# Routing with early ranks, a shorter chain and TensorE fillers; low-rank products in turns; expert up products two blocks ahead

## The diff under test

- Ranks are computed in three parts: tiles 0 to 3 and tiles 4 to 6 as steps of the plan, tile 7 when its logits are there. The rank chain and the group chain are interleaved, and each instruction waits for its own operand only.
- Tile 7's normalisation is two instructions on ScalarE and four on VectorE, in two halves; its turn, copy and router product start on the first half.
- The chain to the slots loses the gates, which are computed after the token lists, and finds the block number by rounding in place of a comparison against 32 starts.
- TensorE gets products of the identity with constants (512 columns, result unused): 6 before tile 7's turn, 3 before the counts, 7 before the token lists, 5 after them.
- The low-rank products go round by output quarter in six banks instead of by kind in four; VectorE copies the gate's part. VectorE's first sigmoid then waits for the seventh of ScalarE's eight evacuations instead of the fourth of twelve.
- In the expert stage the gate of block b + 2, not b + 1, follows down product b; the turn of hidden rows b comes after up product b + 1. The first up product is split around the second turn of gathered rows.

```diff
+        def low_bank(what, q):
+
+            return bank[((0, 1, 2), (4, 5, 3))[q % 2][what]]
...
+        EARLY = [(0, 4), (4, NT - 1)]
+
+        IDLE = [6, 3, 7, 5]
...
-                add("act", ("nm", i), 2.0, ("st", i))
-                add("dve", ("gn", i), 1.15, ("nm", i))
-                add("pool", ("bs", i), 2.4, ("gn", i))
-                add("pe", ("ro", i), 0.9, ("bs", i), ("dr", NT - 1), ("rc", i - 1) if i else None)
+                last = i == NT - 1
+                add("act", ("nm", i), 0.6 if last else 2.0, ("st", i))
+                add("dve", ("gn", i), 2.9 if last else 1.15, ("nm", i))
+                if not last:
+                    add("pool", ("bs", i), 2.4, ("gn", i))
+                add("pe", ("ro", i), 0.9, ("gn" if last else "bs", i), ("dr", NT - 1), ("rc", i - 1) if i else None)
                 add("act", ("rc", i), 1.3, ("ro", i), ("rm", i - 1) if i else None)
                 add("pe", ("rm", i), 0.3, ("rc", i), ("re", i - 1) if i else None)
                 add("act", ("re", i), 0.2, ("rm", i))
+            for n, (lo, hi) in enumerate(EARLY):
+                add("dve", ("rs", n), 5.5, ("re", hi - 1))
...
             sp.wait_ge(S["ids_ready"], 1)
             for i in range(2):
                 sp.wait_ge(xg_in[i], 16)
+            sp.wait_ge(S["gates_done"], 1)
             load_down(4, 4)
...
-                    for a in range(12):
-                        what, j, half = a // 4, a // 2 % 2, a % 2
-                        act.wait_ge(S["aux_done"], a + 1)
-                        dst = (M01, M23, M67)[what][:, j, half * 512:(half + 1) * 512]
-                        if what < 2:
-                            A(dst, bank[a % 4], ACT.Exp, bias=stat[:, 2 * what + j:2 * what + j + 1], scale=-1.0).then_inc(S["aux_evac"], 1)
-                        else:
-                            A(dst, bank[a % 4], ACT.Copy).then_inc(S["aux_evac"], 1)
+                    for q in range(4):
+                        j, half = q // 2, q % 2
+                        for what in range(2):
+                            act.wait_ge(S["low_done"], 3 * q + what + 1)
+                            dst = (M01, M23)[what][:, j, half * 512:(half + 1) * 512]
+                            A(dst, low_bank(what, q), ACT.Exp, bias=stat[:, 2 * what + j:2 * what + j + 1], scale=-1.0).then_inc(S["aux_evac"], 1)
...
+                elif step == "nm" and which[0] == NT - 1:
+
+                    _, var, _, rstd = fin_stat(NT - 1)
+                    act.wait_ge(S["ln_stat"], NT)
+                    A(rstd, var, ACT.Ln, bias=small[:, 34:35]).then_inc(S["achain"], 1)
+                    links[0] += 1
+                    act.wait_ge(S["achain"], links[0])
+                    A(rstd, rstd, ACT.Exp, scale=-0.5).then_inc(S["ln_norm"], 1)
...
-            v.wait_ge(S["aux_evac"], 4)
+            for q in range(4):
+                v.wait_ge(S["low_done"], 3 * q + 3)
+                V.tensor_copy(M67[:, q // 2, q % 2 * 512:(q % 2 + 1) * 512], low_bank(2, q)).then_inc(S["gate_copied"], 1)
+            v.wait_ge(S["aux_evac"], 7)
             link(sigmoid(M01))
...
+            def route_select(lo, hi):
+
+                n = hi - lo
...
+                v.wait_ge(S["rl_ev"], hi)
+                need(mark(TS(rl[:, tiles_], rl[:, tiles_], 1.0, None, ALU.add)))
+                need(mark(V.reciprocal(a, rl[:, tiles_])))
+                need(mark(TT(sel[:, tiles_], a, rbias[:, :].unsqueeze(1).to_broadcast([P, n, NE]), ALU.add)))
...
+                need(g_at)
+                TT(g, t[0], t[2], ALU.max)
+                TT(t[4], t[0], t[2], ALU.min)
+                g_at = mark(TT(t[5], t[1], t[3], ALU.max))
+                r_at = add_rank(1)
...
+                need(g_at)
+                g_at = mark(TT(order, order, top.unsqueeze(2).to_broadcast([P, n, EPG]), ALU.is_equal))
+                need(g_at)
+                TT(rank, rank, gfirst[:, groups].unsqueeze(2).to_broadcast([P, EPG * n, EPG]), ALU.mult).then_inc(S["route_sel"], 1)
...
+                        _, _, minus, rstd = fin_stat(NT - 1)
+                        v.wait_ge(S["ln_norm"], NT)
+                        for c in range(2):
+                            h_ = slice(c * 512, (c + 1) * 512)
+                            part = x1[:, NT - 1, h_]
+                            link(STT(part, part, minus, gb[:, 0, h_], ALU.add, ALU.mult))
+                            last = STT(part, part, rstd, gb[:, 1, h_], ALU.mult, ALU.add)
+                            if c == 0:
+                                last.then_inc(S["x1_half"], 1)
+                                v.wait_ge(S["x1_ready"], NT - 1)
+                        last.then_inc(S["x1_ready"], 1)
+                elif step == "rs":
+                    route_select(*EARLY[which[0]])
...
+            route_select(NT - 1, NT)
+            v.wait_ge(S["route_sel"], len(EARLY) + 1)
...
-            for s, w in enumerate((hi, lo)):
-                link(TT(tmp, pos, w.unsqueeze(2).to_broadcast([P, NT, NE]), ALU.is_equal))
-                link(TT(tmp, tmp, cmb, ALU.mult))
-                link(V.tensor_reduce(gates[:, s, :], tmp, AX.X, ALU.add))
-                link(TT(gates[:, s, :], gates[:, s, :], den, ALU.mult))
-                link(TS(w, w, -1.0, None, ALU.add))
-                V.tensor_copy(slots[:, s, :], w)
-
-            both = rt2[:, 400:416]
-            link(TS(blk, both, 1.0 / P, None, ALU.mult))
-            starts_before = blk_hot.rearrange("p s i b -> p (s i) b")
-            link(TT(starts_before, blk.unsqueeze(2).to_broadcast([P, 2 * NT, NBP]), small[:, 0:NBP].unsqueeze(1).to_broadcast([P, 2 * NT, NBP]), ALU.is_ge))
-            link(V.tensor_reduce(blk, starts_before, AX.X, ALU.add))
-            link(TS(blk, blk, -1.0, None, ALU.add))
-            link(STT(place, blk, -float(P), both, ALU.mult, ALU.add))
...
+            both, slotf = rt2[:, 400:416], rt2[:, 304:320]
+            hi, lo = both[:, 0:NT], both[:, NT:]
+            h_at = mark(V.tensor_reduce(hi, pos, AX.X, ALU.max))
+            need(mark(V.tensor_reduce(lo, pos, AX.X, ALU.add)))
+            need(mark(TT(lo, lo, hi, ALU.subtract)))
+            need(mark(TS(slotf, both, -1.0, None, ALU.add)))
...
+            b_at = mark(TS(blk, slotf, 1.0 / P, -0.5 + 0.5 / P, ALU.mult, ALU.add))
+            V.tensor_copy(slots.rearrange("p s i -> p (s i)"), slotf)
+            need(b_at)
+            need(mark(TS(blk, blk, 12582912.0, None, ALU.add)))
+            need(mark(TS(blk, blk, -12582912.0, None, ALU.add)))
+            need(mark(STT(place, blk, -float(P), slotf, ALU.mult, ALU.add)))
...
             V.tensor_copy(ids[:, :], ef).then_inc(S["ids_ready"], 1)
+
+            need(mark(TT(cmb, aff, rk, ALU.mult)))
+            d_at = mark(V.tensor_reduce(den, cmb, AX.X, ALU.add))
+            for s, w in enumerate((hi, lo)):
+                need(mark(TT(tmp, pos, w.unsqueeze(2).to_broadcast([P, NT, NE]), ALU.is_equal)))
+                need(mark(TT(tmp, tmp, cmb, ALU.mult)))
+                need(mark(V.tensor_reduce(gates[:, s, :], tmp, AX.X, ALU.add)))
+            need(mark(V.reciprocal(den, den)))
+            for s in range(2):
+                last = TT(gates[:, s, :], gates[:, s, :], den, ALU.mult)
+            last.then_inc(S["gates_done"], 1)
...
+            def low_rank(q):
+                j, half = q // 2, q % 2
+                if q >= 2:
+                    pe.wait_ge(S["aux_evac"], 2 * q - 2)
+                    pe.wait_ge(S["gate_copied"], q - 1)
+                for what, (lo, hi) in enumerate(((0, 32), (32, 64), (64, 128))):
+                    MM(low_bank(what, q), low_up[lo:hi, j * P:(j + 1) * P], rw[lo:hi, 6, 1 + half * 512:1 + (half + 1) * 512], start=True, stop=True).then_inc(S["low_done"], 1)
...
+            def idle_products(n):
+
+                for _ in range(n):
+                    MM(bank[3], C(IDENT), cst[:, 0:4, :].rearrange("p a c -> p (a c)"), start=True, stop=True)
+
             def turn_x1(i):
-                pe.wait_ge(S["x1_ready"], i + 1)
+                if i == NT - 1:
+                    idle_products(IDLE[0])
+                last_tile = i == NT - 1
+                if last_tile:
+                    pe.wait_ge(S["x1_half"], 1)
+                else:
+                    pe.wait_ge(S["x1_ready"], i + 1)
                 pe.wait_ge(S["at_evac"], NI // 2)
                 pe.wait_ge(S["da_rstd"], NT)
                 if i >= 1:
                     pe.wait_ge(S["x1_tev"], i)
-                for k in range(KD):
-                    last = turn(bank[4 + k // 4][:, (k % 4) * P:(k % 4 + 1) * P], x1[:, i, k * P:(k + 1) * P])
+                for c in range(2):
+                    if last_tile and c == 1:
+                        pe.wait_ge(S["x1_ready"], NT)
+                    for k in range(4 * c, 4 * c + 4):
+                        last = turn(bank[4 + c][:, (k % 4) * P:(k % 4 + 1) * P], x1[:, i, k * P:(k + 1) * P])
+                    if last_tile and c == 0:
```

(103 more changed lines are left out.)

179 lines of the change are left out of this document (102 added, 77 removed).

## What the kernel has to compute

```python
def rwkv7_time_mix(proj, mu, vecs, w_up, a_up, g_up):
    ...
    r, k, v, xw, xa, xg = jnp.split(xs, RW_SPLITS, axis=-1)
    ...
    log_decay = -math.exp(-0.5) * jax.nn.sigmoid(w0 + jnp.tanh(xw) @ w_up)   # rank 32
    a = jax.nn.sigmoid(a0 + xa @ a_up)                                       # rank 32
    g = jax.nn.sigmoid(xg) @ g_up                                            # rank 64
    ...

def grouped_moe(x, router_w, router_b, w_in, w_down):      # 16 experts in 4 groups, top 2
    b, s, d = x.shape
    xf = x.reshape(b * s, d)
    affinity = jax.nn.sigmoid((xf @ router_w).astype(jnp.float32))
    select = affinity + router_b.astype(jnp.float32)
    grouped = select.reshape(-1, N_EXPERT_GROUPS, EXPERTS_PER_GROUP)
    group_score = lax.top_k(grouped, TOP_K)[0].sum(-1)
    best_group = jnp.argmax(group_score, axis=-1)
    in_group = (jnp.arange(N_EXPERTS) // EXPERTS_PER_GROUP)[None, :] == best_group[:, None]
    _, idx = lax.top_k(jnp.where(in_group, select, -jnp.inf), TOP_K)
    gate = jnp.take_along_axis(affinity, idx, axis=1)
    gate = gate / gate.sum(-1, keepdims=True)
    combine = (jax.nn.one_hot(idx, N_EXPERTS, dtype=jnp.float32) * gate[..., None]).sum(1)
    out = jnp.zeros((b * s, d), jnp.float32)
    for e in range(N_EXPERTS):
        gu = xf @ w_in[e]
        h = jax.nn.silu(gu[:, :D_EXPERT]) * gu[:, D_EXPERT:]
        out = out + combine[:, e:e + 1] * (h @ w_down[e]).astype(jnp.float32)
    return out.reshape(b, s, d).astype(x.dtype)

def reference(...):                                         # SEQ = D_MODEL = 1024, DEPTH = 1
        proj = x @ w_in[l]
        ...                                                 # stick-breaking and differential attention, short convolution, RWKV-7
        mixed = jnp.concatenate([y_sb, y_da, y_sc, y_rw], axis=-1) @ w_out[l]
        x = layer_norm(DEEPNORM_ALPHA * x + mixed, ln_gain[l, 0], ln_bias[l, 0])
        ffn = grouped_moe(x, router_w, router_b, moe_w_in[l], moe_w_down[l])
        x = layer_norm(DEEPNORM_ALPHA * x + ffn, ln_gain[l, 1], ln_bias[l, 1])
```

## Where the time went without the edit

| | before |
|---|---|
| time, median of 3 | 1218.89 us (1216.96 to 1220.11) |
| the profiled execution | 1221.84 us, span 1219.9 us |
| mean granted TensorE clock | 0.935 of full speed |
| busy: PE, DVE, ACT, POOL | 89%, 48%, 32%, 8% of the span |
| PE busy 880 to 890 us, in the routing | 0.99 of 10.00 us |
| DMA share 880 to 890, 960 to 1000 us | 0.19, 0.97 |
| granted clock 846 to 852, 854 to 909, 911 to 913 us | 1.00, 0.50, 1.00 |
| granted clock 156 to 160, 160 to 172, 172 to 174 us | 0.94, 0.50, 0.70 |
| PE waits for expert weights, 910 to 1150 us | 7.6 us once (ends at 1141.5), 2.1 us once |
| last decay square on VectorE ends; its TensorE product is evacuated from | 237.67 us; 247.52 us |

### One profiled run, no edit

The page is one execution under the profiler, slowest core; times in us unless marked ns, Lnnn a source line. Parts: engine busy times, 40 slices in busy tenths (PEclk is TensorE's granted clock), DMA queues, the critical chain, the costliest instruction groups (busy, mean ns, idle before and its releaser), DMA issues.

```text
span 1219.9 us, 18618 instructions
## 1 busy us (share of the span) xinstructions
PE 1080.0 (89%) x7764; PEld 605.1 (50%) x7764; DVE 580.5 (48%) x951; ACT 386.4 (32%) x747; POOL 93.4 (8%) x83
## 2 busy tenths in 40 slices
PE   7999999999999989888899999999468999999700
PEld 4444444444444877766775555456344444443200
DVE  2130575470000776677599777742523233232248
ACT  0000120120001564674557565633002222221034
POOL 0011000100000101010000000110010000000040
PEclk9999979999999989998999999999559999999855
DMA  7281101000110000000003500035526999999474
GB/s 247 86 319 35 52 17 35 17 1 18 34 35 1 3 3 3 2 2 2 3 3 129 217 35 18 18 114 208 230 103 237 367 346 373 344 350 347 202 252 181
DMA packets 54439, 152.21 MB, mean 125 GB/s; under 512 B 8108, under 2 KB 32973, under 8 KB 47693
## 3 DMA queue, kind: packets, MB, share of 16 engines
q1 hardware_dynamic: 49164, 132.05, 29.7%
q0 software_dynamic: 5184, 18.88, 4.2%
HBM read 123.91 MB, written 27.00 MB: 124 GB/s over the span
## 4 chain that ended last, share of the span: by engine, by line
PE 75%; DVE 17%; DMA 4%; ACT 2%; issue 2%; SPq 1%; POOL 0%; POOLq 0%; DVEq 0%; ACTq 0%
PE pb L1442 24%; PE pb L1711 11%; PE pb L1652 9%; PE pb L1518 8%; PE pb L1437 5%; PE pb L1412 4%; PE pz L1591 2%; DVE mixT L1354 2%; PE pb L1620 2%; PE pz L1412 2%; DVE arena L1146 2%; PE pz L1671 2%; DVE arena L1386 1%; DMA mid<-in_moe_w_in 1%; PE pz L1575 1%
## 5 line engine op out<-in xcount | busy, mean ns | idle before, releaser
L1442 PE MATMUL pb<-arena 128*128 128x512 f32 x672 | 294.3, 599 | 2.1 <-DVE arena L992 2.1
L1442 PEld LDWEIGHTS pb<-arena 128*128 128x128 f32 x672 | 128.6, 192 | 164.5 <-issue 163.2
L1652 PE MATMUL pb<-mid,mixT 128*128 128x512 f32 x256 | 118.5, 597 | 0.5 <-DMA mid<-in_w_out 0.5
L1518 PE MATMUL pb<-arena 64*64 64x64 f32 x2944 | 109.5, 224 | 10.0 <-DVE arena L1104 4.9
L1518 PEld LDWEIGHTS pb<-arena 64*64 64x64 f32 x2944 | 97.6, 138 | 25.5 <-DVE arena L1104 7.5
L1352 DVE TENSOR_SCALAR mixT<-mixT 128x256 f32<-128x256 f32 x20 | 5.9, 294 | 184.9 <-ACT mixT L903 184.9
L737 ACT ACTIVATE mid<-pb 128x512 f32<-128x512 f32 x26 | 15.5, 598 | 186.5 <-PE pb L1442 186.5
L1711 PE MATMUL pb<-mid,mixT 128*128 128x512 f32 (+1 forms) x160 | 65.7, 624 | 7.6 <-DMA mid<-in_moe_w_in 7.6
L1652 PEld LDWEIGHTS pb<-mid,mixT 128*128 128x128 f32 x256 | 45.2, 190 | 44.9 <-issue 43.8
L1412 PE MATMUL pb<-cst,arena 128*128 128x128 f32 x352 | 62.0, 294 | 4.0 <-ACT arena L804 2.1
L804 ACT ACTIVATE arena<-pb 128x512 f32<-128x512 f32 (+3 forms) x96 | 46.4, 484 | 43.1 <-PE pb L1412 42.8
(11 more groups left out here) (250 smaller groups left out, 1553.8 us busy)
## 6 DMA issues: line engine op xcount, KB each, us to landing
mid<-in_moe_w_in SPq DMA_DIRECT2D x10, 2048.0 KB, 12.4
arena<-in_w_in SPq DMA_DIRECT2D x21, 512.0 KB, 3.9
vt<-in_moe_w_in SPq DMA_DIRECT2D x5, 2048.0 KB, 12.3
arena<-in_moe_w_in SPq DMA_DIRECT2D x5, 2048.0 KB, 13.2
mid<-in_moe_w_down SPq DMA_DIRECT2D x10, 1024.0 KB, 8.1
y_d<-mixT SPq DMA_DIRECT2D x20, 512.0 KB, 6.7
arena<-in_moe_w_down SPq DMA_DIRECT2D x9, 1024.0 KB, 6.2
qk<-in_moe_w_in SPq DMA_DIRECT2D x8, 1024.0 KB, 11.3
```

Source lines behind the costliest of these rows:

```text
L1442: last = MM(o, wring[:, t % 4, k, :], xT[:, k, half * 512:(half + 1) * 512], start=k == 0, stop=k == KD - 1)
L1518: mm = MM(o[hs, q, :], lhs, rhs, start=first, stop=final)
L1652: last = MM(bank[6 + c], mixT[:, k, i * P:(i + 1) * P], wout[k][:, c * 512:(c + 1) * 512], start=n == 0, stop=n == 7)
```

## Measured

The kernel now needs 1.6% less time.

| | before | after |
|---|---|---|
| time, median | 1219.50 us | 1198.12 us (1197.58 to 1203.58, 4 runs) |
| ratio after to before | | 0.9837, 95% interval 0.9804 to 0.9870 |
| the profiled execution: time, span | 1221.84, 1219.9 us | 1198.38, 1196.6 us |
| mean granted clock of TensorE | 0.935 | 0.958 |

What follows compares the result with a forecast made beforehand. TensorE was taken to bound the kernel nearly everywhere, except the routing, where it waits for VectorE at half clock. 15 us ahead less 2 lost, plus 1 from the low-rank products, gave 1205 us, 1196 to 1217 in 8 of 10 cases.

Steps and rivals of the forecast that it cites:

- the sum: Whole kernel: 13 us kept from routing and expert stage plus 1 us from the low-rank products, giving 1205 us.
- the low-rank products, put at 1 us: Low-rank stage: 13.67 us would become 10.2 at 0.85 each; only 1 us was taken as gain.
- 5 us with the clock: Low-rank stage: up to 5 us could come back if TensorE's clock stayed up.
- the delay of VectorE: After the low-rank products: first sigmoid 6 to 7 us later, squares only 9 us ahead of TensorE's need.
- Tile 7's logits 4 us later, by six fillers of 7 us: Routing: fillers ahead of tile 7's turn take about 7 us, turn, copy and product some 3 us less.
- The chain: Routing on VectorE: last rank chain 4.5 us instead of 7.9, counts to list products about 9 instead of 12.6.
- The list products: End of routing: token-list products take 3.5 us at full clock instead of 7.0; lists ready about 6 us earlier.
- The expert stage 15 us ahead at its start: Start of the expert stage: earlier lists, faster turn, copy and up product, and covered gate wait together give 15 us.
- turn, copy and first up product: Expert stage start: 9.11 us at mostly half clock need 6.8 at full, and the split gives 4 more.
- The feared way to the other side: Routing: fillers do not lift the clock, lists come 6 us later, kernel ends near 1224 us; slower given 0.10.
- Two of the 15 us lost, because DMA could not refill sooner: Expert stage: DMA 0.77 busy in its first 40 us, then 0.96, so 2 of 15 us are let go.
- the 13 us: Routing and expert stage: what remains of the 15 us lead after 2 us are let go.

## Review

### Why the prediction held in its range, and which steps missed

Forecast were 1205 us, between 1196 and 1217; measured 1198.12 us, near the lower end. The gain was 21.4 us where the sum said 14. **The measured outcome has two main causes, worth 10.4 and 8.2 of the 21.4 us.** The shorter chain of VectorE in the routing, with early ranks and tile 7 in halves, took 10.8 us out of the path between tile 6's router product and the end of the token lists; with it and the low-rank turns, and nothing else of the change, the kernel took 1200.23 us, 18.6 us less than the kernel before beside it; without the 8.2 us of the low-rank products that is 10.4 us. And the low-rank products in turns alone, on the kernel before, took it from 1219.64 to 1211.47 us.

**The term that was mis-sized: the low-rank products, put at 1 us; they are worth about 8.** The sum had 0.85 us for each of the twelve, 10.2 us in all, at best 5 us with the clock, and took most of it away again, because VectorE's first sigmoid would start 6 to 7 us later. Three things were different. First, the two 32-row products of a turn read different rows, 0 to 31 and 32 to 63, and overlap: 1.06 us for both, where one in a row of its kind takes 0.86. The stage took 8.45 us instead of 13.6. The Trainium skill ("TensorE: Matmul & The Clock Gate", Part 3, The mechanism) describes this: small products in different row groups of the array run at the same time; the trace agrees, with 1.06 us for the pair. Second, TensorE stayed at 2.4 GHz, where before it fell to 1.2 GHz at about 160 us and was back only at about 173 us; that gave 2 us in the fills behind the stage. With the same six banks and the same engines to empty them, but the products by kind, the stage took 13.15 us, the clock fell, and the kernel took 1217.59 us, so both come from the order. Third, the delay of VectorE, for which the forecast had taken the gain away again, costs TensorE nothing; this is the step that failed. Counted from the first low-rank product the sigmoid started 4.7 us later and not 6 to 7, as the stage had become short, and TensorE's waits from 140 to 420 us were one of 0.8 us, before and after. By kind in six banks it started even 9.4 us later, with the same single wait. As an estimate from these rows, against 10.2 us for twelve products at full clock: of the 7.5 us gained up to the first RWKV product 3.4 are the clock in the stage, 1.8 the overlap and 2.3 the clock in the fills behind it. So the 5 us with the clock came in full.

**Tile 7's logits 4 us later, by six fillers of 7 us: right.** They took 7.53 us, and the lead over the kernel before shrank from 10.6 to 6.7 us there.

**The chain: right, and a little too small.** The rank chain was put at 4.5 us instead of 7.9 and took 3.5; from the end of the first count product to the lists 9 was said instead of 12.6, and it took 7.6. The list products were to take 3.5 us at full clock and took 5.0, as the clock fell during them. The lists were 7.8 us earlier, counted from tile 6's router product (27.1 us instead of 34.9), where 6 was said.

**The expert stage 15 us ahead at its start: right.** It was 26.1 us ahead at the second up product, and 10.6 us of that had come before tile 6's turn; 15.5 are left: 7.8 at the lists' end, 7.7 behind it. The parts that the forecast named do not add up to its 15 exactly: 6 for the lists, 4 for turn, copy and first up product and 3.5 for the gate make 13.5, or 15.8 if the 2.3 us of the up product at full clock are counted apart. And two of the parts that this lead was credited to, the fillers and the expert order, brought nothing measurable at the end.

**Fillers for the clock: no net worth that can be measured.** Without all 21 of them the kernel took 1198.32 us. They cost 2.9 us ahead of the lists' end and give back 2.7 us behind it, in the turn and the first up product, which they let run at 2.4 GHz. The feared way to the other side, that they would not lift the clock, did not happen: it was back at 1.00 before they ended.

**Two of the 15 us lost, because DMA could not refill sooner: the size was too small and the reason wrong.** The stage lost 4.7 us (243.5 instead of 238.8 us from the second up product to the last down product). With a sixth less weight traffic the kernel was only 1.8 us faster. What took the lead was a new wait. In the new order the gate's exponential comes at the end of the up product, just ahead of the copy of the turned hidden rows that the next down product needs; the scaling of the residual rows, 1.05 us in each of eight blocks, stood between the two. In the old order the next up product lay between the copy and the down product and hid both. Moving it two steps ahead in ScalarE's program made the changed kernel 8.7 us faster, 1189.44 us. With the old expert order the kernel took 1198.32 us, as with the new one: as built, that part of the change is worth nothing that can be measured.

**That the 13 us came out is in part luck.** Without the 8.2 us of the low-rank products the gain is 13.2 us, as forecast for everything else. But the expert stage lost 4.7 of its 15.5 us where 2 were said, and 2.0 us that the sum had not came behind the last down product.

What stays open: the profile of the low-rank turns alone gained 10.4 us up to the end of the first up product, counted from its first low-rank product, and only 7.5 of them by the first RWKV product; the other 2.9 us fall in the attention stages. There the granted clock from 380 to 500 us was 0.97 in the profile of before and 0.99 in this one, but the profiles of kernels with the same low-rank turns show both values (0.99 for the changed kernel, 0.97 without its fillers), so the 2.9 us may well be of the execution and not of the change. Why the clock fell with the products by kind and not in turns is open too. Early ranks, the reordered chain and tile 7's halves were not run apart; the trace gives 4.5, 5.0 and 1.4 us for the three stretches.

### What to carry to other kernels

Put small products that use different rows of the array next to each other, and look at the clock behind a row of narrow products even where the engine is busy all the time. Products that only keep the clock up are to be counted on the path that they stand on; here they cost about what they gave. When work is reordered on one engine, follow each instruction of the engines that serve it: one that was hidden before may now stand in front of the only thing that is waited for.

### What was not expected of the hardware

- The granted clock fell to 0.50 while TensorE was busy for 10.00 of 10.00 us, in a row of 32-row and 64-row products by kind, and stayed at 1.00 with the same products in turns. The Trainium skill ("TensorE: Matmul & The Clock Gate", Part 1, What's actually happening) ties the low state to idleness; here no idle time stood ahead of the fall, and the measurement decides.
- On unchanged code some executions had a dip of the clock near 80 us (0.94 and 0.97 over 40 us, 2.1 us of time) and some had not, so that single profiles of the same kernel can differ by that much.
